# Sampled key transposes woven between the score matmuls, V splits moved earlier, and the heads' last pages asked for first

## The chip, the cores and the metric

The kernel is one program on one core of a Trainium2 chip. The metric is the time of one execution in device microseconds (us). Beside the median of three timed executions there is one profiled execution, whose trace the text reads. Engines are named as the profile names them: PE (TensorE matmuls), PEld (its weight loads, shown apart), DVE (VectorE), ACT (ScalarE), POOL (GpSimd) and SP (SyncE, which issues nearly all DMAs).

## What is computed

One step of a hybrid decoder layer for a prompt of 1024 positions and for 8 sampled sequences of 8 new positions each, whose 1024 past keys and values lie in pages of 128 positions. The part that the change touches is the differential attention of the sampled sequences. Cut to what matters:

```python
# per sequence: q, k, v of 8 new positions; past = 8 pages of 128; 8 heads, 2 maps of 64 per head
s_past = einsum('bqhmd,bkhmd->bhmqk', q, k_past) * 64 ** -0.5 + bias
s_new  = einsum('bqhmd,bkhmd->bhmqk', q, k) * 64 ** -0.5 + bias
p = softmax(concat([s_past, s_new]), axis=-1)
w = p[:, :, 0] - lam * p[:, :, 1]
o = einsum('bhqk,bkhe->bqhe', w, v_all)      # then a norm per head, gates, output projection
```

Matmuls are done to fp32 accuracy with three products of a high and a low part (hi*hi, hi*lo, lo*hi), so each operand is "split": ACT copies it to the high part, DVE subtracts that to get the low part.

## The kernel before

Four stages follow each other, each a block of five engine programs with a barrier of all engines at its end: a front, the heads of the prompt (`heads`), the sampled sequences with the output projection (`sampled_and_out`), and the mixer. Inside a stage the order on each engine is written out by hand; semaphores alone hold them together.

**Sampled stage.** Sequence `b` has eight heads. For head `h`, PE transposes the eight key pages (`turn_keys`, L1597, eight 128x128 transposes, "T(h)" below) into two PSUM banks `tb[0]`, `tb[1]`, four pages in each. `keys` on ACT copies each bank to `kt_hi` (L1727) and then the 8 new keys (L1729). `keys` on DVE subtracts to get `kt_lo`, bank by bank (L1897), and then the new keys' part (L1900). The scores of head `g` are nine matmuls of 344 columns (L1624, "S(g)" below). They accumulate over the heads in three banks. PE's loop over `h` puts T(h) ahead of S(h-1):

```python
if 0 < h < H and has(b, 0):
    turn_keys(b, u, h)
...
if h >= 1 and has(b, 0):
    g = h - 1
    ...
    pe.wait_ge(ktlo_done, 16 * b + 2 * g + 2)
    pe.wait_ge(ktn_lo, 8 * b + g + 1)
```

T(h) waits for the low parts of head h-1 (the banks are single), S(h-1) waits for the same low parts; so ACT and DVE work on T(h) while PE does S(h-1). T(0) of the next sequence stands ahead of S(7). After S(g) there may be work of the sequence before: `fold_heads` (L1572) after S(1), the weights' transposition `pt` (L1632, L1634) after S(2), and two `page` products with V (L1584) after each of S(3) to S(6); the last page of the sequence before that follows S(7). Nothing follows S(0), and in sequence 0 nothing follows any S; in sequence 1 nothing follows S(1).

After S(7), DVE adds the bias and reduces the maxima from the score banks (L1950); S(0) of the next sequence overwrites these banks and waits for that (`ttr_done`). ACT then takes the exponentials, DVE scales, PE does `pt`, and ACT and DVE split `pt` (L1760, L1907) before the first `page` (`ptlo_done`). In the table `SPLIT_AT`, head h tells which V pages of the sequence before are split in it (ACT L1783, DVE L1933), after the keys of that head and ahead of the `pt` split of the next. In the last sequence ACT and DVE also split parts of the merged rows and of the output weights, at heads 2, 3, 6, 7 (`OUT_AT`).

**End of the heads.** `TURN` is the written order of one head of the prompt. In the last head SP does not load weights for a next head but asks for the eight key pages of sequence 0, two at four places (`load_pages`, L700). The last two stand where `("P", GB, 2)` stands in `TURN`, behind the output rows of K and of the states. PE transposes sequence 0's first head (L1311) after everything else, four pages and four pages, each four behind its pages. ACT and DVE start on them behind the barrier.

Of the kernel before, what the change touches and what calls it, by code (L numbers as in the profile page):

```python
# [20 lines left out]
NPAGES = PAST // PAGE  # L21
H, HD = 8, 64
# [34 lines left out]
XR, K_, Q_, V_, GA, GB = range(6)  # L57
# [440 lines left out]
def heads(nc, sb, sem, ins, outs, c):  # L498


    ps = c.ps
# [169 lines left out]
    with nc.Block() as block:  # L671
# [12 lines left out]
        @block.sync  # L684
        def _(sp):
            k_rows = outs["k_rows_prompt"].rearrange("o b (t p) h n -> p (o b t) h n", p=128)
            v_rows = outs["v_rows_prompt"].rearrange("o b (t p) h n -> p (o b t) h n", p=128)
            k_new = outs["k_rows_sample"].rearrange("o b t h n -> (o b t) h n")
            v_new = outs["v_rows_sample"].rearrange("o b t h n -> (o b t) h n")

            def load_w(f, g):

                sp.dma_start(w_raw[:, W_SLOT[g], :, :], w_in[:, :, bass.ds(128 * f + COL0[g], 128)])\
                  .then_inc(raw_in[W_SLOT[g]], 16)

            def load_pages(i):

                for n in (2 * i, 2 * i + 1):
                    page = sp.value_load(c.ptab[0:1, n:n + 1], min_val=0, max_val=ins["cache_k"].shape[1] - 1)
                    sp.dma_start(c.k0[:, c.k_first[n], :], ins["cache_k"][0, bass.ds(page, 1), :, :, :]  # L700
                                 .rearrange("a p h n -> p (a h n)")).then_inc(c.k_in[0][n // 4], 16)

            def load_rg(f):

                for i, name in enumerate(("rg_w_a", "rg_w_x")):
                    sp.dma_start(rg_raw[:, i, :], ins[name][0, bass.ds(f, 1), :, :]
                                 .rearrange("a p n -> p (a n)")).then_inc(rg_in, 16)

            def body(f, last):
                m = 0  # L710
                for s in TURN:
                    if s[0] == "P" and s[2] == 2:
                        g, ahead = W_NEXT[s[1]]
                        sp.wait_ge(ring_done, cur(f, NRING, RING[s]))
                        sp.sem_inc(sp_settled, 1)
                        if last and ahead:
                            load_pages(done_last.index(s))
                        else:
                            load_w(f + ahead, g)
                    if s[0] == "RW" and not last:  # L720
                        sp.wait_ge(rglo_done, cur(f, 1, 0))
                        sp.sem_inc(sp_settled, 1)
                        load_rg(f + 1)
                    if s[0] == "TR":
                        big, new = (k_rows, k_new) if s[1] == K_ else (v_rows, v_new)
                        sp.wait_ge(row_done, now(f, 6, m))
                        sp.sem_inc(sp_settled, 1)
                        b0 = CHUNKS[s[2]][0] // 128
                        nb = PROMPT_OF[s[2]] // 128
                        sp.dma_start(big[:, b0:b0 + nb, bass.ds(f, 1), :].rearrange("p t h n -> p t (h n)"),  # L730
                                     rows[:, m % 2, 0:nb, :]).then_inc(rows_out[m % 2], 16)
                        if s[2] == 2:
                            sp.dma_start(new[:, bass.ds(f, 1), :].rearrange("p h n -> p (h n)"),
                                         rows[0:NS, m % 2, 2, :]).then_inc(rows_out[m % 2], 16)
                        m += 1
                    if s == STATES_AT:
                        sp.wait_ge(str_done, now(f, 1, 0))
                        at = 0
                        for name, n in (("rglru_h_prompt", 1), ("rglru_h_sample", DEC_B),
                                        ("rglru_conv_prompt", 3), ("rglru_conv_sample", 3 * DEC_B)):  # L740
                            sp.dma_start(flat(outs[name])[:, bass.ds(128 * f, 128)], st_rows[at:at + n, :])\
                              .then_inc(st_out, 16)
                            at += n
                    if s == ("QK", 7) and not last:
                        sp.wait_ge(c.tiles_out, 16 * 3)
                        sp.wait_ge(ttr_done, cur(f, 16, 15))
                        sp.sem_inc(sp_settled, 1)
                        sp.dma_start(bias[:, :], c.bias_tiles_dram[bass.ds(f + 1, 1), :, :]
                                     .rearrange("a p n -> p (a n)")).then_inc(bias_in, 16)
                    if s[0] == "FG":  # L750
                        sp.wait_ge(mg_done, cur(f, 1, 0))
                        sp.dma_start(c.merged_dram[bass.ds(f, 1), :, :].rearrange("a p n -> p (a n)"),
                                     mg[:, :]).then_inc(mg_out, 16)
            sp.sem_inc(mg_out, 16)
            sp.sem_inc(st_out, 64)
            for u in range(2):
                sp.sem_inc(rows_out[u], 64)
            load_rg(0)
            sp.wait_ge(c.tile0_out, 16)
            sp.dma_start(bias[:, :], c.bias_tiles_dram[0]).then_inc(bias_in, 16)  # L760
            by_map = c.sbias_dram.rearrange("o (h m t) n -> m (o h) t n", h=H, m=2)
            for m in range(2):
                sp.dma_start(by_map[m], bass.AP(tensor=c.bias_rows_dram.tensor, offset=DEC_T - 1,
                                                ap=[[NU, H], [-1, DEC_T], [1, NKEYS]])).then_inc(c.tiles_out, 16)
            turns(sp, body)
            sp.wait_ge(st_out, 64 * (H + 1))
            for u in range(2):
                sp.wait_ge(rows_out[u], 64 * (H + 1))
# [435 lines left out]
        def _(pe):  # L1204
# [3 lines left out]
            def project(f, s, ks):  # L1208
# [11 lines left out]
                if ks[-1] == KT - 1:  # L1220
                    last_.then_inc(ring_done, 1)

            def body(f, first, last):
                for s in TURN:
                    if s == ("PV", 3) and not last:
                        project(f + 1, ("P", K_, 0), range(0, KT // 2))
                    if s == ("SQ", 3) and not last:
# [76 lines left out]
            with pe.Fori(1, H - 1) as f:  # L1304
                body(f, False, False)
            body(H - 1, False, True)
            pe.wait_ge(ttr_done, 16 * (H + 1))
            for hf in range(2):
                pe.wait_ge(c.k_in[0][hf], 64)
                for n in range(4 * hf, 4 * hf + 4):  # L1310
                    last_ = pe.transpose(ps[:, 3 + hf, 128 * (n % 4):128 * (n % 4 + 1)],  # L1311
                                         c.k0[:, c.k_first[n], 0:128], c.ident[:, :])
                last_.then_inc(c.tk0_done, 1)

# [8 lines left out]
    return np.concatenate([sel, m[:, None].astype(np.float32)], 1)  # L1325


SPLIT_AT = {2: (0,), 3: (1,), 4: (2, 3), 5: (4, 5), 6: (6,), 7: (7,)}
PV_AT = {4: (0, 1), 5: (2, 3), 6: (4, 5), 7: (6, NPAGES), 8: ()}
LAST = DEC_B - 1  # L1330
SPLIT_LAST = {1: (0,), 2: (1, 2), 3: (3, 4), 4: (5,), 5: (6,), 7: (7,)}
# [4 lines left out]
def sampled_and_out(nc, sb, sem, ins, outs, c):  # L1336
# [125 lines left out]
    def has(b, d):  # L1462

        return not isinstance(b, int) or 0 <= b - d < DEC_B

    def at_start(b):

        return isinstance(b, int) and b == 0

    with nc.Block() as block:  # L1470
# [95 lines left out]
        def _(pe):  # L1566
# [19 lines left out]
                if n < NPAGES:  # L1586
                    last.then_inc(page_done, 1)

            def turn_keys(b, u, h):

                for hf in range(2):
                    if h == 0:
                        pe.wait_ge(c.k_in[u][hf], 32 * (b - u) + 64)
                    pe.wait_ge(ktlo_done, 16 * b + 2 * h + hf - 1)
                    for n in range(4 * hf, 4 * hf + 4):
                        at = c.k_first[n] if at_start(b) else n
                        last = pe.transpose(tb[hf][:, 128 * (n % 4):128 * (n % 4 + 1)],  # L1597
                                            k_raw[u][:, at, 128 * h:128 * (h + 1)], c.ident[:, :])
                    last.then_inc(tk_done, 1)

            def body(b, u):
                for h in range(H + 1):
                    if 0 < h < H and has(b, 0):
                        turn_keys(b, u, h)
                    if h == H and has(b, 0) and has(b, -1):
                        turn_keys(b + 1, 1 - u, 0)
# [4 lines left out]
                    if h >= 1 and has(b, 0):  # L1611
# [9 lines left out]
                        for cc in range(3):  # L1621
                            keys = slice(SC * cc, SC * (cc + 1))
                            for x, (q, k) in enumerate(((qd_hi, kt_hi), (qd_hi, kt_lo), (qd_lo, kt_hi))):
                                last = pe.matmul(S3[:, cc, :], q[:, 128 * g:128 * (g + 1)], k[:, g % 2, keys],  # L1624
                                                 start=(g == 0 and x == 0), stop=(g == H - 1 and x == 2))
                        last.then_inc(qkh_done, 1)
                    if h == 2 and has(b, 2):
                        fold_heads(b - 1)
# [1068 lines left out]
```

## Time and profile before

| what | value |
|---|---|
| timed, median of 3 | 2102.52 us (2102.33 to 2103.08) |
| profiled execution | 2101.0 us, its span 2099.2 us |
| PE busy in the span | 2039.7 us (97%) |
| DVE, ACT busy | 1389.2 us (66%), 995.9 us (47%) |
| mean granted clock of TensorE | 0.993 |
| stages by the trace | heads to 862 us, sampled sequences to about 1130 us |

A profile's busy matmul is longer than the step to the next one, since matmuls are pipelined: steps are read from starts. In the table, "span" is what the trace covers, and the 1.8 us around it belong to the execution.

### The profile page before, as it was taken

How to read it: one execution, taken by the hardware profiler on the slowest of the kernel's cores; microseconds unless marked ns; L12 is line 12 of the kernel's file. 1: busy time of each engine (PE TensorE's matmuls, PEld its weight loads, DVE VectorE, ACT ScalarE, POOL GpSimd, SP SyncE). 2: the span in 40 equal slices, each digit the busy share in tenths (PEclk: the TensorE clock that was granted, in tenths of full speed). 3: DMA queues.
4: the chain of work that ended last, by engine and by line, in shares of the span. 5: the costliest groups of instructions: out<-in, count | busy, mean ns of one | idle time of the engine just before them, and what ended most of it. 6: DMA issues, size and time to landing. Idle time of an engine off the chain costs nothing. (4 is left out here: it accounts for less than half of the span.)

```text
span 2099.2 us, 36742 instructions
## 1 busy us (share of the span) xinstructions
PE 2039.7 (97%) x12164; PEld 1895.8 (90%) x12164; DVE 1389.2 (66%) x3026; ACT 995.9 (47%) x1825; POOL 10.7 (1%) x24
## 2 busy tenths in 40 slices
PE   5999999999999999899999999999999999999998
PEld 4899999999999999899987889898989898989896
DVE  5676767666666767688785458474847474757476
ACT  5575756666575756667675234131314141313133
POOL 0000000000000000000000000000000000000000
PEclk9999999999999999999999999999999999999999
DMA  6321211111111112687863322020202010202012
GB/s 181 135 60 54 64 48 61 49 60 51 55 51 55 51 57 88 239 286 275 286 226 111 116 60 71 22 71 21 70 22 64 28 61 21 71 12 80 11 52 97
DMA packets 166610, 183.16 MB, mean 87 GB/s; under 512 B 11034, under 2 KB 138522, under 8 KB 166507
## 3 DMA queue, kind: packets, MB, share of 16 engines
q1 hardware_dynamic: 165604, 177.82, 26.0%
q10 hardware_dynamic: 903, 4.13, 0.5%
q8 instruction: 45, 0.74, 0.1%
q14 instruction: 58, 0.48, 0.1%
HBM read 162.71 MB, written 24.46 MB: 89 GB/s over the span
## 5 line engine op out<-in xcount | busy, mean ns | idle before, releaser
L1218 PE MATMUL ps<-h_hi,w_hi 128*128 128x384 f32 (+1 forms) x1136 | 381.6, 336 | 9.3 <-DVE v_lo L1141 6.8
L1218 PE MATMUL ps<-h_hi,w_lo 128*128 128x384 f32 (+1 forms) x1136 | 371.6, 327 | 0.0
L2274 PE MATMUL ps<-h_hi,f_w_hi 128*128 128x320 f32 (+1 forms) x1136 | 370.7, 326 | 0.8 <-PEq L1470 0.8
L1218 PE MATMUL ps<-h_lo,w_hi 128*128 128x384 f32 (+1 forms) x1136 | 371.3, 327 | 0.0
L2274 PE MATMUL ps<-h_hi,f_w_lo 128*128 128x320 f32 (+1 forms) x1136 | 370.4, 326 | 0.0
L2274 PE MATMUL ps<-h_lo,f_w_hi 128*128 128x320 f32 (+1 forms) x1136 | 370.2, 326 | 0.0
L2353 ACT ACTIVATE yc<-ps,f_prm 128x384 f32<-128x384 f32 x144 | 93.6, 654 | 555.2 <-PE ps L2274 386.2
L2254 PE MATMUL ps<-d_hi,act 128*128 128x512 f32 x816 | 257.0, 390 | 1.6 <-DVE d_lo L2457 1.6
L1218 PEld LDWEIGHTS ps<-h_hi,w_hi 128*128 128x128 f32 x1136 | 214.8, 189 | 12.7 <-DVE v_lo L1141 7.2
L1218 PEld LDWEIGHTS ps<-h_lo,w_hi 128*128 128x128 f32 x1136 | 214.5, 189 | 0.6
L2274 PEld LDWEIGHTS ps<-h_hi,f_w_hi 128*128 128x128 f32 x1136 | 213.2, 188 | 1.5 <-issue 1.1
L1218 PEld LDWEIGHTS ps<-h_hi,w_lo 128*128 128x128 f32 x1136 | 213.9, 188 | 0.0
L2274 PEld LDWEIGHTS ps<-h_lo,f_w_hi 128*128 128x128 f32 x1136 | 213.2, 188 | 0.3
L2274 PEld LDWEIGHTS ps<-h_hi,f_w_lo 128*128 128x128 f32 x1136 | 213.2, 188 | 0.0
L2408 DVE TENSOR_TENSOR x<-x,ps 128x512 f32<-128x512 f32 x144 | 97.4, 687 | 137.4 <-PE ps L2254 134.5
L2254 PEld LDWEIGHTS ps<-d_hi,act 128*128 128x128 f32 x816 | 153.2, 188 | 33.9 <-DVE d_lo L2457 1.8
L2254 PE MATMUL ps<-d_lo,act 128*128 128x512 f32 x432 | 168.2, 389 | 0.0
L2479 DVE SCALAR_TENSOR_TENSOR yc<-ps,f_prm,yc 128x383 f32<-128x383 f32 x144 | 82.2, 571 | 92.5 <-ACT yc L2353 90.2
L920 ACT ACTIVATE E<-E,nmx 128x256 f32<-128x256 f32 (+7 forms) x128 | 98.2, 770 | 14.8 <-DVE nmx L1163 9.8
L1159 DVE CUSTOM_DVE_ANT_0 E<-ps,bias 128x256 f32<-128x256 f32 (+7 forms) x128 | 91.4, 752 | 20.1 <-PE ps L1270 19.6
L1897 DVE TENSOR_TENSOR kt_lo<-ps,kt_hi 128x512 fp32r<-128x512 f32 x128 | 82.4, 684 | 30.6 <-ACT kt_hi L1727 30.3
L2254 PEld LDWEIGHTS ps<-d_lo,act 128*128 128x128 f32 x432 | 81.1, 188 | 16.7
(294 smaller groups left out, 3645.3 us busy)
## 6 DMA issues: line engine op xcount, KB each, us to landing
k<-in_cache_k SPq DMA_DIRECT2D x64, 512.0 KB, 6.0
v_raw<-in_cache_v SPq DMA_DIRECT2D x64, 512.0 KB, 4.7
w_raw<-in_w_in SPq DMA_DIRECT2D x48, 512.0 KB, 3.9
f_raw<-in_w_up SPq DMA_DIRECT2D x48, 512.0 KB, 3.9
f_raw<-in_w_down SPq DMA_DIRECT2D x24, 512.0 KB, 3.5
bias<-bias_tiles_dram SPq DMA_DIRECT2D x8, 576.0 KB, 3.7
merged_dram<-mg SPq DMA_DIRECT2D x8, 544.0 KB, 2.7
xt<-in_x_prompt SPq DMA_DIRECT2D x8, 512.0 KB, 8.0
```

Source lines behind the costliest of these rows:

```text
L920: act.activation(E[i][:, 0:n], E[i][:, 0:n], ACT.Exp, bias=nmx[:, i:i + 1], accum_out=den[:, i:i + 1]).then_inc(exp_done, 1)
L1159: dve.tensor_tensor_reduce(out=halves(E[i], j), in0=scores(i, j), in1=halves(bias, j, c0), scale=1.0, scalar=-3e38, op0=ALU.add, op1=ALU.m ...
L1218: last_ = pe.matmul(bank(s)[:, 0:n], w[:, W_SLOT[g], k, :], x[:, k, off:off + n], start=(k == 0 and i == 0), stop=(k == KT - 1 and i == 2))
L1897: dve.tensor_tensor(kt_lo[:, h % 2, at], tb[hf], kt_hi[:, h % 2, at].bitcast(F32), ALU.subtract).then_inc(ktlo_done, 1)
L2254: l_ = pe.matmul(ps[:, down_bank(e), :], a, w[:, j, 512 * hf:512 * (hf + 1)], start=(j == 0 and i == 0), stop=(j == GF - 1 and i == len(pa ...
L2274: l_ = pe.matmul(ps[:, e % 6, 0:n], w[:, p, k, :], x[:, k, off:off + n], start=(k == 0 and i == 0), stop=(k == KT - 1 and i == 2))
L2353: act.activation(yc[:, e % 3, 0:n], ps[:, e % 6, 0:n], ACT.Identity, bias=prm[:, p, FCONV_W:FCONV_W + 1], scale=prm[:, p, FCONV_W - 1:FCON ...
L2408: dve.tensor_tensor(x2, x2, ps[:, down_bank(e), :], ALU.add).then_inc(add_done, 1)
L2479: link(dve.scalar_tensor_tensor(out=y[:, 1:np_], in0=x[:, 0:np_ - 1], scalar=w[1], in1=y[:, 1:np_], op0=ALU.mult, op1=ALU.add))
```

## The change

It has two parts, and adds or removes no matmul, copy or DMA.

In the last prompt head, SP asks for pages 6 and 7 at `("TR", K_, 2)`, ahead of the K rows and states, once the same projection as before has ended. The eight transposes of L1311 become `first_keys`: four stand ahead of `("PV", 3)`, four ahead of `("SQ", 3)`.

In the sampled stage T(h) for h = 1 to 7 no longer stands ahead of S(h-1): one transpose follows each of the first eight score matmuls of S(h-1). T(0) stays where it was. `SPLIT_AT` moves V pages 1, 2, 3 and 4 one head earlier.

```diff
@@ heads, SP
+                    if last and s == ("P", GB, 2):
+                        continue
+                    if last and s == ("TR", K_, 2):
+                        sp.wait_ge(ring_done, cur(f, NRING, RING[("P", GB, 2)]))
+                        sp.sem_inc(sp_settled, 1)
+                        load_pages(done_last.index(("P", GB, 2)))
@@ heads, PE
+            def first_keys(hf):
+                if hf == 0:
+                    pe.wait_ge(ttr_done, 16 * (H + 1))
+                pe.wait_ge(c.k_in[0][hf], 64)
+                for n in range(4 * hf, 4 * hf + 4):
+                    last_ = pe.transpose(ps[:, 3 + hf, 128 * (n % 4):128 * (n % 4 + 1)],
+                                         c.k0[:, c.k_first[n], 0:128], c.ident[:, :])
+                last_.then_inc(c.tk0_done, 1)
...
+                    if last and s == ("PV", 3):
+                        first_keys(0)
+                    if last and s == ("SQ", 3):
+                        first_keys(1)
...
-            pe.wait_ge(ttr_done, 16 * (H + 1))
-            for hf in range(2):
-                pe.wait_ge(c.k_in[0][hf], 64)
-                for n in range(4 * hf, 4 * hf + 4):
...
@@ tables
-SPLIT_AT = {2: (0,), 3: (1,), 4: (2, 3), 5: (4, 5), 6: (6,), 7: (7,)}
+SPLIT_AT = {2: (0, 1), 3: (2, 3), 4: (4,), 5: (5,), 6: (6,), 7: (7,)}
+WOVEN = (1, 2, 3, 4, 5, 6, 7)
@@ sampled_and_out, PE
+            def turn_page(b, u, h, n):
+                hf = n // 4
+                if n % 4 == 0:
                     if h == 0:
                         pe.wait_ge(c.k_in[u][hf], 32 * (b - u) + 64)
                     pe.wait_ge(ktlo_done, 16 * b + 2 * h + hf - 1)
...
+                if n % 4 == 3:
                     last.then_inc(tk_done, 1)
...
-                    if 0 < h < H and has(b, 0):
+                    woven = h in WOVEN and has(b, 0)
+                    if 0 < h < H and has(b, 0) and not woven:
                         turn_keys(b, u, h)
...
                                 last = pe.matmul(S3[:, cc, :], q[:, 128 * g:128 * (g + 1)], k[:, g % 2, keys],
                                                  start=(g == 0 and x == 0), stop=(g == H - 1 and x == 2))
+                                if woven and 3 * cc + x < NPAGES:
+                                    turn_page(b, u, h, 3 * cc + x)
```

On PE, at the beginning of the sampled stage, before the change: T(1) of sequence 0 (`ident,k`) ahead of S(0) (`kt`, `qd`).

```order
L1565 UNCONDITIONAL_BRANCH
L1597 MATMUL ps<-ident,k 128x128 x8
L1624 MATMUL ps<-kt_hi,qd_hi 128x344
L1624 MATMUL ps<-kt_lo,qd_hi 128x344
L1624 MATMUL ps<-kt_hi,qd_lo 128x344
```

The same place on PE in the changed kernel:

```order
L1579 UNCONDITIONAL_BRANCH
L1645 MATMUL ps<-kt_hi,qd_hi 128x344
L1611 MATMUL ps<-ident,k 128x128
L1645 MATMUL ps<-kt_lo,qd_hi 128x344
L1611 MATMUL ps<-ident,k 128x128
L1645 MATMUL ps<-kt_hi,qd_lo 128x344
L1611 MATMUL ps<-ident,k 128x128
```

The transposes of T(1) now stand inside S(0), one behind each matmul, and none stands ahead of it.

On SP at the end of the heads, before the change (`rows` and `st_rows` are outputs of the last head, `k` the key pages of sequence 0):

```order
L730 DMA out_k_rows_prompt<-rows 128x2x128
L733 DMA out_k_rows_sample<-rows 64x128
L741 DMA out_rglru_h_prompt<-st_rows 1x128
L741 DMA out_rglru_h_sample<-st_rows 8x128
L741 DMA out_rglru_conv_prompt<-st_rows 3x128
L741 DMA out_rglru_conv_sample<-st_rows 24x128
L699 TENSOR_LOAD ptab
...
L700 DMA k<-in_cache_k 128x1024
...
L700 DMA k<-in_cache_k 128x1024
L730 DMA out_v_rows_prompt<-rows 128x2x128
```

The same place on SP in the changed kernel:

```order
L700 DMA k<-in_cache_k 128x1024
...
L700 DMA k<-in_cache_k 128x1024
L736 DMA out_k_rows_prompt<-rows 128x2x128
L739 DMA out_k_rows_sample<-rows 64x128
L747 DMA out_rglru_h_prompt<-st_rows 1x128
L747 DMA out_rglru_h_sample<-st_rows 8x128
L747 DMA out_rglru_conv_prompt<-st_rows 3x128
L747 DMA out_rglru_conv_sample<-st_rows 24x128
L736 DMA out_v_rows_prompt<-rows 128x2x128
```

The two page loads have changed places with the six output DMAs.

## Rows read from the trace of the kernel before

**Rows 1.** Stretches: length, busy PE, PEld, DVE, ACT, POOL; PE clock, DMA share, GB/s.
```profile
862.00:869.00 7.00, 4.96 (x22) 4.89 (x23) 3.47 (x10) 3.50 (x10) 2.06 (x2) 0.53 0.78 272
...
977.99:1009.26 31.27, 31.25 (x207) 28.34 (x207) 24.99 (x46) 21.93 (x44) 0.00 (x0) 1.00 0.78 269
```
**Rows 2.** Timeline (start, duration, engine, line), PE: two transpose groups of sequence 0.
```profile
870.81 1.04 PE L1597 MATMUL ps<-ident,k 128*128 128x128 f32 x8
...
873.10 1.03 PE L1597 MATMUL ps<-ident,k 128*128 128x128 f32 x8
```
**Rows 3.** Timeline of PEld behind the first of these groups.
```profile
871.57 0.19 PEld L1624 LDWEIGHTS ps<-kt_hi,qd_hi 128*128 128x128 f32 x1
871.68 0.19 PEld L1624 LDWEIGHTS ps<-kt_lo,qd_hi 128*128 128x128 f32 x1
```
**Rows 4.** Timelines of ACT and DVE: second bank of that group, and new keys.
```profile
871.94 0.59 ACT L1727 ACTIVATE kt_hi<-ps 128x512 fp32r<-128x512 f32 x1
...
872.68 0.68 DVE L1897 TENSOR_TENSOR kt_lo<-ps,kt_hi 128x512 fp32r<-128x512 f32 x1
873.28 0.16 DVE L1900 TENSOR_TENSOR kt_lo<-k_new,kt_hi 128x8 fp32r<-128x8 f32 x1
```
**Rows 5.** Timeline of PE: last matmul of sequence 3's scores, first of sequence 4's.
```profile
975.88 0.32 PE L1624 MATMUL ps<-kt_hi,qd_lo 128*128 128x344 f32 x1
...
977.99 0.42 PE L1624 MATMUL ps<-kt_hi,qd_hi 128*128 128x344 f32 x1
```
**Rows 6.** Timeline of DVE there: end of the score reduction.
```profile
977.58 0.08 DVE L1950 DVE_READ_ACCUMULATOR2_ANT s_mx<- 128x1 f32 x1
```
**Rows 7.** Timeline of PE in sequence 4: fold, pt, and the transposes behind it.
```profile
981.89 1.85 PE L1572 MATMUL ps<-s_fold,o2s 128*128 128x8 f32 x16
...
985.92 1.89 PE L1632 MATMUL ps<-C,P 128*128 128x64 f32 x16
...
987.95 1.09 PE L1597 MATMUL ps<-ident,k 128*128 128x128 f32 x8
```
**Rows 8.** Timelines of ACT and DVE in sequence 4: V splits and the pt split.
```profile
982.01 1.06 ACT L1783 ACTIVATE sv_hi<-v_raw 128x1024 fp32r<-128x1024 f32 x1
...
988.78 0.69 DVE L1907 TENSOR_TENSOR pt_both<-ps,pt_both 128x512 fp32r<-128x512 f32 x1 [1.05 <-ACT pt_both L1762]
...
990.88 2.36 DVE L1933 TENSOR_TENSOR sv_lo<-v_raw,sv_hi 128x1024 fp32r<-128x1024 f32 x2
```
**Rows 9.** Timeline of PE around the heads' end; in brackets idle time and releaser.
```profile
850.95 0.31 PE L1218 MATMUL ps<-h_hi,w_lo 128*128 128x320 f32 x1
...
858.02 0.70 PE L1302 MATMUL ps<-sq,ones 128*128 128x256 f32 x2 [0.75 <-ACT oT L938]
...
861.20 0.66 PE L1311 MATMUL ps<-ident,k 128*128 128x128 f32 x4 [2.04 <-DMA k<-in_cache_k]
864.04 1.97 PE L1597 MATMUL ps<-ident,k 128*128 128x128 f32 x8 [2.19 <-DVE kt_lo L1897]
865.66 0.64 PE L1624 MATMUL ps<-kt_hi,qd_hi 128*128 128x344 f32 x1
```
**Rows 10.** Timelines of SP's queue and of DVE around the heads' end.
```profile
853.12 0.30 SPq L741 DMA_DIRECT2D out_rglru_conv_sample<-st_rows  x1
854.84 1.52 SPq L700 DMA_DIRECT2D k<-in_cache_k  x2
...
861.28 0.36 SPq L752 DMA_DIRECT2D merged_dram<-mg  x1
...
864.58 0.90 DVE L1869 TENSOR_TENSOR qd_lo<-q_new,qd_hi 64x48 fp32r<-64x48 f32 x4
```
**Rows 11.** The eight page loads of L700, from issue to landing.
```profile
DMA to landing us min/median/max: 3.3/4.1/5.2
```
**Rows 12.** Timeline of PE in the heads: single transpose, second projection matmul behind it.
```profile
775.30 0.33 PE L1280 MATMUL ps<-ident,E 128*128 128x128 f32 x1
...
775.64 0.33 PE L1218 MATMUL ps<-h_lo,w_hi 128*128 128x384 f32 x1
```

More of the change, by code:

```diff
@@ L1306, in _ @@
             body(H - 1, False, True)
-            pe.wait_ge(ttr_done, 16 * (H + 1))
-            for hf in range(2):
-                pe.wait_ge(c.k_in[0][hf], 64)
-                for n in range(4 * hf, 4 * hf + 4):
-                    last_ = pe.transpose(ps[:, 3 + hf, 128 * (n % 4):128 * (n % 4 + 1)],
-                                         c.k0[:, c.k_first[n], 0:128], c.ident[:, :])
-                last_.then_inc(c.tk0_done, 1)
 SC = NKEYS // 3
@@ L1587, in page @@
                     last.then_inc(page_done, 1)
-            def turn_keys(b, u, h):
-                for hf in range(2):
+            def turn_page(b, u, h, n):
+                hf = n // 4
+                if n % 4 == 0:
                     if h == 0:
@@ L1594, in turn_keys @@
                     pe.wait_ge(ktlo_done, 16 * b + 2 * h + hf - 1)
[L1595 to L1598, printed above, removed]
+                at = c.k_first[n] if at_start(b) else n
+                last = pe.transpose(tb[hf][:, 128 * (n % 4):128 * (n % 4 + 1)],
+                                    k_raw[u][:, at, 128 * h:128 * (h + 1)], c.ident[:, :])
+                if n % 4 == 3:
                     last.then_inc(tk_done, 1)
+            def turn_keys(b, u, h):
+                for n in range(NPAGES):
+                    turn_page(b, u, h, n)
             def body(b, u):
                 for h in range(H + 1):
-                    if 0 < h < H and has(b, 0):
+                    woven = h in WOVEN and has(b, 0)
+                    if 0 < h < H and has(b, 0) and not woven:
                         turn_keys(b, u, h)
```

## The prediction

> **What bounds the kernel now.** I read the page first: TensorE is busy nearly all the time, so what counts is whether a stage leaves gaps on PE. Then busy time by stretch: over sequence 4 of the sampled stage PE is busy 31.25 of 31.27 us at full clock, while DVE has 24.99 and ACT 21.93 [rows 1]. The stage is bound by PE's own instructions, and ACT and DVE just keep pace. Then the timelines of PE and PEld. From one group of eight transposes to the next in sequence 0, where nothing else stands between, it is 2.29 us [rows 2]. The last transpose starts at 871.57, when the first score matmul's load starts [rows 2, 3]: 7 steps in 0.76, 0.109 each. The nine score matmuls take the rest, 2.29 - 0.87 = 1.42, or 0.157 each. Last the timelines of ACT and DVE, to see what runs under those 1.42: T(h)'s split. The order before is a pipeline of two steps, T(h) ahead of S(h-1), so that the split of T(h) has S(h-1) as cover.
>
> **The change part by part.** *Weaving, PE's own time.* 56 groups of T (8 sequences, h = 1 to 7), 448 transposes. A transpose's load lies under the score matmul ahead of it. But the load of the score matmul behind it can start only with the transpose, and takes 0.11 until the next load starts [rows 3]; the transpose's stream is too short to hide it. So a pair costs 0.157 + 0.11, nine and eight cost 2.29 as before: I take 0. From above: a single transpose between other matmuls has 0.34 to the second matmul behind it [rows 12]; less 0.175 for one matmul of 384 columns (estimated from 0.157 at 344) that is 0.17, 0.06 more than in a group, or +27 us for 448. From below: if only its stream counted, 128/344 of 0.157 = 0.058, it would be 0.05 x 448 = 23 us less. I stay at 0 because the row shows the very step from a transpose to a score matmul.
>
> The Trainium skill (TensorE: Matmul & The Clock Gate, "Step-by-step: what each phase is for") says that the next matmul's weights load while the present one runs. Taken for every transpose and matmul alike, this rule would give the 23 us gain. Here the trace agrees for the load under a score matmul, not for the one under a transpose, which is shorter than the load.
>
> *Weaving, the pipeline.* This decides. T(h) and S(h) both need the low parts of what stands one step ahead: S(h-1) and T(h) need those of head h-1, S(h) those of head h. Now T(h) ends only with S(h-1), and the next thing on PE, S(h) with T(h+1) in it, waits for T(h)'s split with no cover but one matmul. In the trace T(h) ends at 871.85 and DVE's last piece of it, the new keys, at 873.44: 1.59 us [rows 2, 4], in which the second bank stood behind the first on ACT and DVE. Woven, the first bank is long done, so I count the second bank's work alone: 0.59 on ACT, 0.68 on DVE, 0.08 more for the new keys, three handovers of 0.04 (estimated): 1.47, and 0.11 for the load that is no longer under anything: 1.58. The ninth score matmul ends about with the last transpose's recorded end, so all of it is idle time. Bounds: 1.46 without handovers, 1.70 by the 1.59.
> Where other work follows S(h-1) it covers this: the fold (1.85), pt (2.03 to the next group) [rows 7], two V pages (eight matmuls of 512 columns, estimated at 0.234 each from 0.157: 1.87). It is bare in sequence 0 six times (S(0) to S(6)), in sequence 1 twice, in sequences 2 to 7 once, behind S(0): 14 x 1.58 = **22.1** (20.4 to 23.8). In sequence 0 also the next sequence's T(0), bare behind S(6), waits bank by bank: its first bank is ready 1.50 behind the fourth transpose, of which 1.07 is the rest of S(6), 0.4; the second bank is 0.6 later than PE gets there: **1.0**.
>
> *Between sequences.* The last matmul of S(7) starts at 975.88, the next sequence's S(0) at 977.99, and DVE's reduction of the scores ends at 977.66 [rows 5, 6]. These 2.1 us were filled by a V page and T(1), 0.87. T(1) now stands inside S(0), behind the wait; the wait ends no sooner, so its 0.87 come on top: 7 x 0.87 = **6.1**.
>
> *V splits.* In head 3 ACT and DVE now split two V pages instead of one before they get to pt's split. Let E be the end of T(3). Keys on ACT take about 0.65 and the V copy 1.06, so the first V subtraction starts at E + 1.75; two take 2.36, pt's 0.69 with a small one about 0.8 [rows 8]: E + 4.9, with handover and load E + 5.05. PE gets to the first V page at E + 2.03 (pt) + 2.29 = E + 4.32: 0.7 us, six times (sequences 1 to 6): **4.4**. With one page in head 3 it would be E + 3.9, and nothing. What the splits leave free in heads 4 and 5 buys nothing, since PE did not wait there.
> In sequence 7 ACT and DVE split parts of the output weights too, ahead of the V pages at heads 2 and 3; another 1.2 us on the same chain, and the last splits come later: I take **3** (0, if before it waited for those parts itself, to 5).
>
> *Heads' end.* PE idled 2.04 for pages 6 and 7 and 2.19 behind the barrier [rows 9]. But the barrier needs SP too: SP issues the merged rows at 861.28 to 861.64, after DVE's last merge, which follows the matmul at 858.02 through ACT and DVE [rows 9, 10]. PE's second four transposes were through at the same time. So taking PE out of it frees nothing by itself. SP could ask once the projection ends (850.95 and 0.31 more) and needs about 1.4 to read the page number, as from 853.42 to 854.84 [rows 9, 10]: about 852.7, 2.1 earlier, the second page about 853.9. It lands after 3.3 to 5.2 [rows 11]: 857.2 to 859.1. Four transposes (0.44) now stand ahead of the matmul of 858.02, so that it starts between its old time and 859.5, and the barrier moves with it: 0 to +1.5, I take +0.5 (4.1 to landing). The six output DMAs that were passed land before the barrier still, at most 1 us is at risk. Behind the barrier S(0) waits no more for T(1) (865.66) but for DVE's second query part, about 865.05 [rows 9, 10]: -0.6. Together **0** (-1 to +1.5).
>
> Sum: 0 + 22.1 + 1.0 + 6.1 + 4.4 + 3 + 0 = 36.6. The profiled execution takes 2101.0 us (span 2099.2), so 2137.6 for its like; the timed median of 2102.52 lies 1.5 above the profiled one, so 2139.
>
> **The rivals.** *Dearer pairs* (a step of 0.17 behind every transpose, as behind the single one): +27, 2166, half of it 2153. For it: the only single transpose shown. Against: that matmul stood behind semaphore waits, the pairs have none.
> *The clock falls in sequence 0.* Around the barrier it was 0.53 [rows 1]: eight transposes take 864.04 to 865.66 there, 0.2 each [rows 9]. If it stays at 1.2 GHz while PE idles 1.58 of every 3.9 us, a period grows by the 2.29 once more, less the slack in it: about +2 for six periods, +12, 2151. Against: the clock rose behind the barrier before, and a period still is more work than idling.
> *Loads hidden.* Every load lies under the stream ahead of it, also the one behind a transpose: -23, 2116. That is how the Trainium skill's page named above has it; against it stands the load step of [rows 3].
> *Faster than before.* Each transpose vanishes wholly in the score matmuls' shadow: -0.109 x 448 = -49, 2090. It decides from 37/448 = 0.08 gained per transpose, that is if one costs less than 0.03 us. Against: the same load step.
> *No change:* the edit does move the transposes; only if hidden loads and the open pipeline cancel, 2102.
>
> **How the numbers follow.** Forecast 0.69 (2129 to 2149), dearer pairs 0.11, low clock 0.10, loads hidden 0.06, faster 0.03, no change 0.01. The range 2122 to 2158 holds the forecast, the clock and half of the dearer pairs, and leaves out the rest. About 0.2% is what a measurement can tell from no change here: faster 0.03, same 0.02, slower 0.95.
>
> **What would show it.** In the trace after: periods of sequence 0 near 3.9 us instead of 2.29, with an idle entry of about 1.6 on a score matmul, released by DVE's new keys; the same behind S(0) of every sequence; about 3.2 us more per sequence from 2 to 6; 1 us idle ahead of S(0), released by the reduction; 0.7 at the first V page, released by pt's split; the barrier between 861.9 and 863.4. A step from transpose to score matmul other than 0.11 breaks the first term. The forecast is wrong if ACT and DVE finish a bank sooner than 1.47 us behind its last transpose, or if PE finds work to do meanwhile.

## The result and the profile after

The changed kernel takes 2141.64 us (median of 4, 2141.26 to 2143.34) against 2102.80 us for the kernel before on the same chip (4 runs): ratio 1.0185, 95% interval 1.0173 to 1.0198. It is slower by 38.8 us; 2139 was forecast. Its profiled execution takes 2141.93 us, the span in it 2140.1.

First the page of the changed kernel. The columns are busy time, share of the span and instructions.

```profile
span 2140.1 us, 36734 instructions
PE 2049.3 (96%) x12164; PEld 1900.3 (89%) x12164; DVE 1392.1 (65%) x3026; ACT 1001.2 (47%) x1825; POOL 10.7 (1%) x24
```

The span has grown by 40.9 us, PE's recorded busy time by only 9.6: the rest is idle. Two stretches of the changed kernel answer to [rows 1], one period of sequence 0 and the whole of sequence 4:

```profile
878.12:882.09 3.97, 2.55 (x17) 2.34 (x18) 1.46 (x3) 1.29 (x3) 0.00 (x0) 1.00 1.03 409
1004.68:1039.14 34.46, 31.97 (x207) 28.72 (x207) 25.25 (x46) 22.49 (x43) 0.00 (x0) 1.00 0.71 244
```

Sequence 4 was gapless on PE; now it is 3.19 us longer and 2.49 of it are gaps. A period of sequence 0 was 2.29 and is 3.97. What PE waits for in the sampled stage (862 to 1145 us; total, times, longest):

```profile
PE ps L1645 <- DVE kt_lo L1923: 20.0, 16, 1.4
PE ps L1645 <- DVE qd_lo L1892: 7.2, 2, 6.4
PE ps L1645 <- DVE s_mx L1973: 5.2, 6, 1.5
PE ps L1598 <- DVE pt_both L1932: 3.0, 7, 1.5
```

L1645 is the score matmul, L1923 the subtraction of the new keys that ends T(h)'s split. One such period on PE, a score matmul and a transpose by turns:

```profile
878.12 0.40 PE L1645 MATMUL ps<-kt_hi,qd_hi 128*128 128x344 f32 x1 [1.42 <-DVE kt_lo L1923]
878.35 0.27 PE L1611 MATMUL ps<-ident,k 128*128 128x128 f32 x1
878.38 0.41 PE L1645 MATMUL ps<-kt_lo,qd_hi 128*128 128x344 f32 x1
878.62 0.27 PE L1611 MATMUL ps<-ident,k 128*128 128x128 f32 x1
878.65 0.40 PE L1645 MATMUL ps<-kt_hi,qd_lo 128*128 128x344 f32 x1
...
880.27 0.40 PE L1645 MATMUL ps<-kt_hi,qd_lo 128*128 128x344 f32 x1
882.09 0.40 PE L1645 MATMUL ps<-kt_hi,qd_hi 128*128 128x344 f32 x1 [1.42 <-DVE kt_lo L1923]
```

A pair is 0.269 from start to start (8 pairs from 878.12 to 880.27), which is 0.157 + 0.112: woven or in a block [rows 2, 3], a transpose adds the same 0.11. Only the sum is the same, not the steps in it: the weight loads start 0.13 and 0.14 apart here, behind a score matmul and behind a transpose.

```profile
878.22 0.14 PEld L1611 LDWEIGHTS ps<-ident,k 128*128 128x128 f32 x1
878.35 0.19 PEld L1645 LDWEIGHTS ps<-kt_lo,qd_hi 128*128 128x128 f32 x1
878.49 0.14 PEld L1611 LDWEIGHTS ps<-ident,k 128*128 128x128 f32 x1
```

Behind the ninth matmul PE stands still until 882.09. In the meantime ACT and DVE work on the second bank (same stretch, timelines of ACT and of DVE):

```profile
880.55 0.60 ACT L1750 ACTIVATE kt_hi<-ps 128x512 fp32r<-128x512 f32 x1 [0.48 <-PE ps L1611]
```

```profile
881.18 0.69 DVE L1920 TENSOR_TENSOR kt_lo<-ps,kt_hi 128x512 fp32r<-128x512 f32 x1 [0.39 <-ACT kt_hi L1750]
881.79 0.16 DVE L1923 TENSOR_TENSOR kt_lo<-k_new,kt_hi 128x8 fp32r<-128x8 f32 x1
```

They are the same instructions as in [rows 4], but ACT now waits for PE ahead of them, DVE for ACT, and PE for DVE behind them. Between sequences 3 and 4, PE's last score matmul, V page and next S(0), and the end of DVE's score reduction, answer to [rows 5, 6]:

```profile
1002.57 0.32 PE L1645 MATMUL ps<-kt_hi,qd_lo 128*128 128x344 f32 x1
...
1003.43 0.40 PE L1598 MATMUL ps<-sv_lo,pt_both 128*128 128x512 f32 x1
1004.68 0.42 PE L1645 MATMUL ps<-kt_hi,qd_hi 128*128 128x344 f32 x1 [0.85 <-DVE s_mx L1973]
```

```profile
1004.27 0.08 DVE L1973 DVE_READ_ACCUMULATOR2_ANT s_mx<- 128x1 f32 x1
```

Both are 2.11 us apart, before and after. T(1) used to lie in it; now there are 0.85 idle, and T(1) is paid for elsewhere. In sequence 4, pt, the first V page and DVE's work ahead of it answer to [rows 7, 8]:

```profile
1015.13 1.89 PE L1655 MATMUL ps<-C,P 128*128 128x64 f32 x16
...
1020.06 0.49 PE L1598 MATMUL ps<-sv_hi,pt_both 128*128 128x512 f32 x1 [0.31 <-DVE pt_both L1932]
```

```profile
1016.84 2.36 DVE L1956 TENSOR_TENSOR sv_lo<-v_raw,sv_hi 128x1024 fp32r<-128x1024 f32 x2 [0.28 <-ACT sv_hi L1806]
1019.12 0.68 DVE L1930 TENSOR_TENSOR pt_both<-ps,pt_both 128x512 fp32r<-128x512 f32 x1
1019.72 0.20 DVE L1932 TENSOR_TENSOR pt_both<-ps,pt_both 8x64 fp32r<-8x64 f32 x1
```

Two V subtractions now stand ahead of pt's, and the first V page waits for it. The heads' end, PE and SP's queue, answers to [rows 9, 10]:

```profile
851.56 0.31 PE L1224 MATMUL ps<-h_hi,w_lo 128*128 128x320 f32 x1
...
859.28 0.66 PE L1235 MATMUL ps<-ident,k 128*128 128x128 f32 x4 [1.40 <-DMA k<-in_cache_k]
859.77 0.60 PE L1322 MATMUL ps<-sq,ones 128*128 128x256 f32 x2
866.72 0.66 PE L1645 MATMUL ps<-kt_hi,qd_hi 128*128 128x344 f32 x1 [6.35 <-DVE qd_lo L1892]
```

```profile
852.70 1.81 SPq L700 DMA_DIRECT2D k<-in_cache_k  x2
...
862.93 0.36 SPq L758 DMA_DIRECT2D merged_dram<-mg  x1
```

The pages are asked for 2.14 us sooner, but the matmul behind the transposes (L1322) starts 1.75 later than before and the merged rows leave SP 1.65 later. Of each, 0.61 is there already when the projection ends (its last matmul, at 850.95 before, stands at 851.56 here).

From the starts of the S(0), the shift against before grows like this (us):

| stretch | grows by | forecast |
|---|---|---|
| up to S(0) of sequence 0, without the 0.61 | 0.4 | 0 |
| sequence 0 | 14.2 | 11.4 (6 x 1.58, 1.0, 0.87) |
| sequence 1 | 4.9 | 4.7 (2 x 1.58, 0.87, 0.7) |
| sequences 2 to 6, each | 3.2 | 3.15 (1.58, 0.87, 0.7) |
| sequence 7 and all behind it | 4.6 | 4.6 (1.58, 3) |

### The profile page after: what moved, and what is told of

It is laid out like the page before. It is cut to its first block and busy times, and to the rows that moved or that the text cites. A ratio compares the mean times of both kernels' runs of the same rounds, so it can differ in the third digit from the quotient of the medians.

```text
span 2140.1 us, 36734 instructions
## 1 busy us (share of the span) xinstructions
PE 2049.3 (96%) x12164; PEld 1900.3 (89%) x12164; DVE 1392.1 (65%) x3026; ACT 1001.2 (47%) x1825; POOL 10.7 (1%) x24
## 5 line engine op out<-in xcount | busy, mean ns | idle before, releaser
L1611 PE MATMUL ps<-ident,k 128*128 128x128 f32 x504 | 130.9, 276 | 0.7 <-DVE kt_lo L1920 0.7
L1750 ACT ACTIVATE kt_hi<-ps 128x512 fp32r<-128x512 f32 x128 | 75.7, 597 | 101.3 <-PE ps L1611 98.1
L1645 PE MATMUL ps<-kt_hi,qd_hi 128*128 128x344 f32 x192 | 76.2, 397 | 32.4 <-DVE kt_lo L1923 20.0
```

What stands on the lines that cost most here:

```text
L1750: act.activation(kt_hi[:, h % 2, 512 * hf:512 * (hf + 1)], tb[hf], ACT.Copy)\
```

## The experiments

The theory is the prediction's: woven, the loop between PE and ACT/DVE is open, and it costs wherever nothing else covers the split. Its rivals are dearer pairs, loads that a transpose does hide, a lower clock, and a price that lies in the V splits or the heads' end. Each kernel is compared with the kernel before on its own chip.

**The weave alone.** Old splits, old heads' end.

```diff
+WOVEN = (1, 2, 3, 4, 5, 6, 7)
+                                if woven and 3 * cc + x < NPAGES:
+                                    turn_page(b, u, h, 3 * cc + x)
```

> The kernel before with the weaving alone, all 56 groups, old SPLIT_AT and old heads' end. Theory (open pipeline): loses 14 bare places x 1.6 to 1.7, seven T(1) that no longer cover the score reduction (0.87 each), 1 at the first sequence's end, 2 to 4 for the low clock in the first sequence: +33 us (29 to 36), about 2135; the waits at the first V page are gone. Rival (the V splits are what costs): under +15.

2135.85 us, ratio 1.0157 (1.0140 to 1.0174): +33 us of the change's 38.8.

**The weave without sequence 0.** The edit is against the weave alone.

```diff
-                    woven = h in WOVEN and has(b, 0)
+                    woven = h in WOVEN and has(b, 0) and not at_start(b)
```

> As the weaving alone, but with sequence 0 in the old order. Theory: sequence 0 takes its old 20.6 us again, and with it go six bare waits, the 1.0 ahead of the next sequence's transposes and the longer stretch at low clock: 13 us less than the weaving alone, about 2122; low clock 7 us long as before the change. Rival (the loss is even over all groups): 7 of 56 groups, 4 us less.

2122.75 us, 1.0093 (1.0076 to 1.0110): 13.5 us less than the whole weave, by the ratios.

**The weave only where other work covers it.** 41 of the 56 groups: heads 3 to 7 from sequence 1 on, head 2 from sequence 2 on. The edit is against the weave alone.

```diff
-                    woven = h in WOVEN and has(b, 0)
+                    woven = 0 < h < H and has(b, 0) and (h >= 3 and has(b, 1) or h == 2 and has(b, 2))
```

> The kernel before with transposes woven only where other work of PE follows the scores: heads 3 to 7 from sequence 1 on, head 2 from sequence 2 on, 41 of 56 groups; old SPLIT_AT, old heads' end. Theory (a woven group costs no PE time, and the wait opens only where nothing covers it): +6 us (2 to 10), about 2108, without idle entries over 0.6 us on the score matmuls behind covered groups. Rival (each transpose between two matmuls costs PE more than in a group): 41/56 of the loss, +25 us or more.

2108.61 us, 1.0023 (1.0014 to 1.0032): +5 us. Three quarters of the weave cost a seventh of its price. With two V pages as cover a woven period of its sequence 4 is 4.18 (995.66 to 999.84), 4.16 before. Dearer pairs would have cost here too, and hidden loads would have gained here; neither is seen.

**Two transposes behind each of the first four matmuls, and all eight behind the first.** The number of pairs changes, and with it nothing but the time at which T(h) ends. Both edits are against the weave alone.

```diff
-                                if woven and 3 * cc + x < NPAGES:
-                                    turn_page(b, u, h, 3 * cc + x)
+                                if woven and 3 * cc + x < NPAGES // 2:
+                                    turn_page(b, u, h, 2 * (3 * cc + x))
+                                    turn_page(b, u, h, 2 * (3 * cc + x) + 1)
```

```diff
-                                if woven and 3 * cc + x < NPAGES:
-                                    turn_page(b, u, h, 3 * cc + x)
+                                if woven and cc + x == 0:
+                                    turn_keys(b, u, h)
```

> As the weaving alone, but two transposes behind each of the first four score matmuls, so that five matmuls instead of one lie behind the last transpose. Theory (what counts is the cover behind the last transpose): each bare wait falls from 1.6 by 4 x 0.157 = 0.63, 14 x 0.63 = 9 us less, and 1 to 3 less between sequences: 2124 (2121 to 2127). Rival (each switch from transpose to matmul costs): half as many switches, half of the loss, 2119.

2124.16 us, 1.0100 (1.0083 to 1.0117).

> As the weaving alone, but all eight transposes behind the first score matmul, eight matmuls of cover behind them. Theory: the bare wait falls by 7 x 0.157 = 1.1 to about 0.5, 15 us less, 2 to 3 less between sequences; what stays is the 0.87 between sequences, since S(0) still waits ahead of all transposes: 2117 (2113 to 2120). Rival (each switch costs): one switch in eight is left, 2106.

2117.73 us, 1.0070 (1.0053 to 1.0087). PE in a period of sequence 0 of this kernel:

```profile
876.98 0.40 PE L1632 MATMUL ps<-kt_hi,qd_hi 128*128 128x344 f32 x1 [0.49 <-DVE kt_lo L1910]
877.21 1.03 PE L1598 MATMUL ps<-ident,k 128*128 128x128 f32 x8
878.00 0.41 PE L1632 MATMUL ps<-kt_lo,qd_hi 128*128 128x344 f32 x1
...
879.99 0.40 PE L1632 MATMUL ps<-kt_hi,qd_hi 128*128 128x344 f32 x1 [0.47 <-DVE kt_lo L1910]
```

The earlier T(h) is through, the less PE waits. The period in sequence 0 is 3.97 woven one by one, 3.34 two by two, 3.01 here and 2.29 before, with the same 17 matmuls. In the pairs of two, 878.44 to 878.82 is 0.38 = 0.157 + 2 x 0.112, so the price of a transpose has not moved. It is its place against its own split that costs.

**The V splits alone.**

```diff
-SPLIT_AT = {2: (0,), 3: (1,), 4: (2, 3), 5: (4, 5), 6: (6,), 7: (7,)}
+SPLIT_AT = {2: (0, 1), 3: (2, 3), 4: (4,), 5: (5,), 6: (6,), 7: (7,)}
```

> The kernel before with the new SPLIT_AT alone, transposes in their old order. Theory (the order of the transposes is what costs, the splits only add to it): pt's split is ready at about the time that PE gets to the first V page, +1 us (0 to 3.5), about 2103.5. Rival (the moved V splits are what costs): +20 us or more.

2106.46 us, 1.0014 (1.0005 to 1.0023), +2.9. First V page of sequence 1, and of sequence 4, on PE:

```profile
898.21 0.50 PE L1584 MATMUL ps<-sv_hi,pt_both 128*128 128x512 f32 x1 [0.34 <-DVE pt_both L1909]
...
991.85 0.40 PE L1584 MATMUL ps<-sv_hi,pt_both 128*128 128x512 f32 x1
```

In sequence 1 the period is 0.6 longer than before (4.76 against 4.15), in sequences 2 to 6 nothing: in the old order T(3) is through before S(2), which gives the split chain that much slack. That sequence 1 has less of it may come from the fold, which it lacks (S(1) to S(2) is 2.29 there, 4.03 later); no run tests this. The rest is in sequence 7, and it is not the split chain's alone. Here is S(2) to S(4) of sequence 7, before and with the splits alone (length; PE, PEld, DVE, ACT, POOL busy; granted clock; DMA):

```profile
1077.46:1087.94 10.48, 9.02 (x64) 7.90 (x61) 9.44 (x14) 8.69 (x16) 0.00 (x0) 1.00 0.20 66
```

```profile
1079.00:1092.22 13.22, 10.46 (x64) 9.43 (x61) 11.30 (x15) 9.69 (x17) 0.00 (x0) 0.87 0.20 57
```

It is 2.7 us longer, but the clock was lower, and PE was busy 1.4 us longer with the same matmuls. What the splits alone cost there stays open.

**The whole change with the old splits.** The edit is against the changed kernel.

```diff
-SPLIT_AT = {2: (0, 1), 3: (2, 3), 4: (4,), 5: (5,), 6: (6,), 7: (7,)}
+SPLIT_AT = {2: (0,), 3: (1,), 4: (2, 3), 5: (4, 5), 6: (6,), 7: (7,)}
```

> The whole change but the old table of V splits. Theory (the splits cost only where the weave has taken the slack: 0.55 us per sequence from 1 to 6 and about 1.7 in the last, 5 us): about 2136.5, within 1.5 us of the weave alone. Rival (the splits cost the 2.9 us that they cost alone, and the rest of the change's 38.8 is the heads' end under the weave, with its longer stretch of low clock in sequence 0): about 2138.7.

2138.07 us, 1.0163 (1.0149 to 1.0177). By the ratios the splits cost 4.6 us on the weave, and the heads' end 1.3. Each of these ratios is open by about 3 us to either side, so the times do not decide between the theory (2136.5) and the rival (2138.7); the traces show that both have a part. The splits first: the period from S(3) to S(4) is 4.29 here in sequences 1 to 6 and 4.78 to 4.87 in the changed kernel, 3.1 in six; S(2) to S(4) of sequence 7 is 9.21 here and 10.92 there, 1.7. That is 4.8, as in the theory. Now the heads' end under the weave, the rival's part: the first three periods of sequence 0, of this kernel (length; PE, PEld, DVE, ACT, POOL busy; granted clock; DMA):

```profile
867.97:873.92 5.95, 4.66 (x18) 3.98 (x18) 1.77 (x5) 1.59 (x4) 0.00 (x0) 0.50 0.92 314
873.92:879.25 5.33, 3.91 (x17) 3.45 (x18) 1.45 (x3) 1.29 (x3) 0.00 (x0) 0.72 1.08 375
879.25:883.22 3.97, 2.55 (x18) 2.34 (x18) 1.45 (x3) 1.29 (x3) 0.00 (x0) 1.00 1.03 411
```

The first two of the weave alone, which has the old heads' end:

```profile
866.78:872.73 5.95, 4.65 (x18) 3.98 (x18) 1.78 (x5) 1.59 (x4) 0.00 (x0) 0.62 0.95 327
872.73:876.71 3.98, 2.56 (x18) 2.35 (x18) 1.46 (x3) 1.29 (x3) 0.00 (x0) 1.00 1.09 362
```

With weave and heads' end together the second period is at the low clock for most of its length and takes 5.33 (5.46 in the changed kernel) instead of 3.98. From the projection's last matmul to S(0) it is 15.84 here, 15.15 in the changed kernel and 14.12 in the weave alone.

**The heads' end alone**, and the same with the second four transposes behind `("SQ", 3)`.

```diff
+                    if last and s == ("TR", K_, 2):
...
+                        load_pages(done_last.index(("P", GB, 2)))
...
+                    if last and s == ("PV", 3):
+                        first_keys(0)
+                    if last and s == ("SQ", 3):
+                        first_keys(1)
```

```diff
-                    if last and s == ("SQ", 3):
-                        first_keys(1)
+            first_keys(1)
```

> The kernel before with the first part of the change alone: pages asked for early, four first-head transposes ahead of PV 3 and four ahead of SQ 3. Theory (the barrier hangs on SQ 3, which now stands behind the pages): SQ 3 starts 1.2 us later, the barrier too, +1.0 us in all (0.3 to 1.6), about 2103.5. Rival (PE's wait for the pages was on the path): -2 us, about 2100.5.

2104.05 us, 1.0003 (0.9994 to 1.0012).

> As the kernel before with early pages and four transposes ahead of PV 3, but the second four behind SQ 3 instead of ahead of it. Theory: SQ 3, the merge and SP's last DMA keep their times, the barrier stays within 0.3 us of where it was, time within 0.5 us of before, though PE waits less for pages. Rival (PE's wait for the pages was on the path): -2 us.

2102.88 us, 0.9997 (0.9988 to 1.0006). Neither can be told from before. The traces say the same: from the projection's last matmul to S(1) of sequence 0 it is 18.16 to 18.62 in the five kernels with the old heads' end and the old order in sequence 0, 18.07 with four transposes ahead of the merge chain, 19.08 with eight. The early pages gain nothing by themselves, and the second four transposes cost between half a microsecond and one in these traces. In the trace of the first kernel, PE idles 1.73 for the pages and then 5.33 behind the barrier, in the second 4.86 behind it: PE no longer waits so long for the pages, but it waits for the barrier instead.

**The merged rows asked for ahead of the output weights.** Comparing the traces showed a wait at the beginning of sequence 7, of ACT for the merged rows: 2.0 us in the kernel before, 3.5 and 2.9 in the two kernels of the heads' end, 2.5 with the splits alone, none in the changed kernel or the weave alone, 0.2 to 1.6 in the other weaves. SP asks for the rows no sooner in the changed kernel (2.4 us ahead of sequence 7's S(0), 2.5 before), but with the longer period behind S(0) ACT comes to them 7.0 us behind S(0), and not 4.3. In both kernels of the heads' end, and in the covered weave, the granted clock from S(2) to S(4) of sequence 7 is 0.85 or 0.86 besides. The row of the heads' end alone:

```profile
ACT m_hi L1762 <- DMA o_raw<-merged_dram: 3.5, 1, 3.5
```

So the kernel before and its near kin pay something there that the changed kernel does not, and their times hang on it. One edit, on the kernel before, takes it out:

```diff
                     sp.wait_ge(tk_done, 16 * b)
+                    if b == LAST:
+                        for t in range(2):
+                            load_m(t)
                     for k in range(4 * half, 4 * half + 4):
                         sp.dma_start(w_rows(c.ow_raw, k), c.w_out[:, k, :]).then_inc(ow_in[half], 16)
-                if isinstance(b, int) and b == LAST:
-                    for t in range(2):
-                        load_m(t)
```

> Before, with one thing changed: in the last sequence SP asks for the two merged-row loads ahead of the four output-weight loads, no longer behind them. Theory (the last sequence's price is not the V splits, but ACT waiting for those rows: 1.99 us in the trace of before, about 3.5 us with the heads' part alone, none in the changed kernel, whose sequence 7 comes later): the rows are asked for 2 us sooner, ACT's wait goes, and PE's two periods behind S(2) of sequence 7 shrink from 10.5 to about 9: -1 to -2.5 us, about 2101.5. Rival: the weights, 3 us later now, become the wait, or PE is held there by the V and pt splits: no change.

2100.63 us, 0.9989 (0.9980 to 0.9998): 2.3 us faster than the kernel before by the ratio, a small gain, but its interval leaves out 1. SP asks for the rows first, and ACT takes them with no wait:

```profile
1067.10 1.06 SPq L1500 DMA_DIRECT2D o_raw<-merged_dram  x2
1068.20 3.45 SPq L1531 DMA_DIRECT2D ow_raw<-in_w_out  x4
```

```profile
1075.84 1.06 ACT L1749 ACTIVATE m_hi<-o_raw 128x1024 fp32r<-128x1024 f32 x1
```

From S(2) to S(4) of sequence 7 it is 8.53 now (1078.00 to 1086.53), 10.48 before. **With the early pages besides:**

> The early page loads with the second four transposes behind SQ 3 (within 0.5 us of before when run alone) and the merged rows ahead of the weights, nothing else of the change. Theory: the two do not touch, so the time is that of the kernel with the rows alone, within 0.7 us, about 2101.3. Rival: a sequence 0 that starts sooner brings sequence 7 to the rows' loads sooner, and gives it back: same as before.

2101.50 us, 0.9992 (0.9983 to 1.0001), not to be told from the rows alone. ACT waits for the weights now, 0.7 us, which was the rival of the run before, where it did not show. Sequence 7 starts no sooner here (1071.79 against 1071.68), so this run's own rival did not come into play.

```profile
ACT ow_hi L1764 <- DMA ow_raw<-in_w_out: 0.7, 1, 0.7
```

## Why the prediction came out

**The pairs: right in the sum.** 0 was taken; a pair is 0.269 in the trace of after, 0.38 with two transposes. The single step is not the forecast one: it named a step other than 0.11 as the sign against it, and the loads of a woven pair stand 0.13 and 0.14 apart. The sum held all the same; which load of a pair is left uncovered, the rows do not tell. The Trainium skill (TensorE: Matmul & The Clock Gate, "Step-by-step: what each phase is for") has the next weights load under the present matmul. For score matmuls behind each other, at 0.157, the traces agree; a transpose adds its 0.11 in every arrangement that ran, so the 23 us which this rule would have given are not there. The Trainium skill (TensorE: Matmul & The Clock Gate, "LDWEIGHTS (loading the stationary operand)") has a load last its columns divided by 1.2, in ns, which makes 107 for 128 columns, an estimate; the step of 0.109 to 0.112 us per transpose is near it.

**The open pipeline: right in kind, a little small in size.** A bare period costs 3.97 - 2.29 = 1.68, not 1.58 (inside the bounds of 1.46 to 1.70). Weave alone, without sequence 0, covered groups only, two by two, eight at once: all five came out within 2 us of what the open pipeline gives.

**Ahead of T(0) in sequence 0: right.** S(6) to S(7) is 4.29; less 2.29 and less T(0)'s 0.87 for the group that is now there besides, 1.13 are left, 1.0 was forecast.

**Between sequences: right.** The 2.11 us are unchanged with 0.85 of them idle, and the period that T(7) came into, S(6) to S(7), grows by 0.8.

**The V splits: mis-sized.** 4.4 + 3 = 7.4 were forecast. It is 0.48 to 0.58 in each of six sequences and 1.7 in sequence 7, 4.8 in all; the ratios give 4.6. In sequence 4 the first V page stands 4.93 behind pt's start, where 5.05 was reckoned, and without the splits PE would be there at 2.03 + 2.42 = 4.45 (the period of 4.29 less two V pages), not at 4.32. As the chain was reckoned, with PE at the first V page 4.3 behind T(3), the price needs the weave: without it sequences 2 to 6 pay nothing.

**The heads' end: the sign was open, and 0 was a little low.** It was +0.4 up to S(0) in the trace of after, no more than the kernels with the old end and the old order differ there among themselves (14.71 to 15.11 from the projection's last matmul). Of its two terms the -0.6 came out (14.12 in the weave alone), and the early transposes took 1.0 (1.7 in the changed kernel with the old splits) where 0.5 was taken. The kernel with this part alone is within 0.2% of before.

**The clock in sequence 0: this step failed.** The forecast counted it as 0, because a woven period is more work than idling; the rival had it at about 2 us in each of six periods. The trace of after, the first three periods:

```profile
866.72:872.66 5.94, 4.65 (x17) 3.98 (x18) 1.77 (x5) 1.58 (x4) 0.00 (x0) 0.50 0.95 322
872.66:878.12 5.46, 4.04 (x18) 3.58 (x18) 1.46 (x3) 1.29 (x3) 0.00 (x0) 0.71 1.07 374
```

The first is at the low clock (1.2 GHz) as a whole and 1.97 longer than at the high one (before: 3.64 - 2.29 = 1.35 longer), the second for the greater part, 1.49 longer; from the third on it is 2.4 GHz. The Trainium skill (TensorE: Matmul & The Clock Gate, "HAM oscillation — how this bites in real kernels") tells of DMA waits of about 3 to 5 us between groups of matmuls that bring the clock down again and again; here the shorter gaps, 1.42 us in each of the later periods, did not. The rise came later, no more. The two long periods cost 2.1 us; 0.6 of them the weave alone pays too. The 1.35 to which this is compared moves by itself: with the same order in sequence 0 the first period took 3.04 to 3.90 in four other traces. With six bare waits 0.1 longer and the 0.13 ahead of T(0) it makes the 2.8 by which sequence 0 is longer than forecast.

The spans differ by 40.9, 4.3 more than the sum of 36.6: 2.8 in sequence 0, 0.4 at the heads' end, 0.6 ahead of it and some tenths in sequences 1 to 6. There the splits cost 1.3 less than forecast in all, which hides that each of the covered periods grew as well, by 0.02 to 0.15 (weave alone, 0.3 in each sequence); the forecast had them at 0. In sequence 7 the 4.6 are those of the forecast, but by luck: 3 of them were to be the splits, which are 1.7. Against the kernel with the rows first, which has no wait for them, S(0) to S(7) is 5.3 longer: 1.7 behind S(0), 2.4 from S(2) to S(4) with the splits in it, and 1.1 where T(7) came in. Against the kernel before it is only 3.4, since the wait for the merged rows went; the other 1.2 stand behind S(7), and no run tells why. So part of the nearness of 2139 is luck: with the splits at their 4.8 the sum would have been 6.9 below the measured 40.9, not 4.3. The medians differ by 38.8 only, since the profiled execution of before (2101.0) lies 1.8 below its median.

## What to carry to other kernels

An order that looks like needless blocking (eight transposes, then nine matmuls) can be a pipeline: before weaving two streams on one engine, ask which other engine works on the one while the other runs, and whether anything else covers it then. A weave gives nothing by itself if a short instruction adds as much time between others as in a block (0.11 us here): read that off a block of them first. Time that a change leaves idle is seen as a wait for something innocent (the new keys' 0.16 us subtraction here): follow it back to the instruction that began late.

## What the runs showed of the hardware

How long the low clock lasted behind the barrier differed between the kernels. In the changed kernel PE idled 6.35 us in one piece ahead of S(0), and the woven periods behind it idle too: the granted clock was 0.50 over the first period and 0.71 over the second. With the same weave, but 1.98 and 3.27 idle with four transposes between them, it was 0.62 and 1.00; with a long idle (5.33), but the old order behind it, with no gaps, 0.75 and 1.00 in this trace of the heads' end alone:

```profile
868.52:871.50 2.98, 2.98 (x19) 2.97 (x18) 1.46 (x3) 1.17 (x4) 0.00 (x0) 0.75 0.99 352
871.50:873.79 2.29, 2.29 (x20) 2.27 (x19) 1.36 (x3) 1.18 (x4) 0.00 (x0) 1.00 0.96 345
```

Both kernels with weave and early transposes show the longer stretch, none of the eleven others does; each has been traced once, so this is seen, not settled, and what decides it was not tested. At the low clock, the transposes of a woven period, with a score matmul between them, stood 0.50 us apart (867.17 and 867.67 in the changed kernel), 0.27 at the high one.
